# First feed-forward part of a decoder layer: two plain column tiles instead of four, two more pairs of tiles by Strassen's scheme

## The chip, the cores and the metric

The kernel runs on one core of one Trainium2 chip. The metric is the device time of one execution in microseconds (us); before, the median of three timed runs is 1045.75 us (1045.68 to 1053.85). The engines are called as in the profile: PE (matrix products), PEld (its weight loads), DVE (vector), ACT (scalar, activation functions), POOL (GpSimd), SP (the queue that issues the weight loads from memory).

## The reference, cut to what matters

528 tokens (16 learned ones and 512 of the input) of width 1024 go through a feed-forward part, a token mixer, a second feed-forward part and a last norm. The change touches the first feed-forward part alone:

```
def swiglu(h, w_gate, w_up, w_down):
    return (jax.nn.silu(h @ w_gate) * (h @ w_up)) @ w_down
...
h = h + 0.5 * swiglu(rmsnorm(h, ffn1_norm[layer]), ffn1_w_gate[layer], ffn1_w_up[layer], ffn1_w_down[layer])
```

w_gate and w_up are 1024 x 2816, w_down is 2816 x 1024, all float32.

## The kernel before, in words

**Three products for one.** Every factor is held as a high part (rounded to the fast format of PE) and a low part (what is left), and a product is high x high + high x low + low x high. ACT makes high parts (`hi`, line 1974, of weights; `x_high`, line 2024, of inputs), POOL makes the low parts of plain weights (`lo`, line 1855; the subtractions are all at line 1852, 256 columns in each instruction), DVE those of activations.

**Plain tiles.** The 2816 columns of gate and up are 22 tiles of 128. `GROUPS` (line 49) cuts them into six groups; the first (`PLAIN` tiles) is computed plainly. One product is 8 k-tiles x 3 terms x 2 halves of the tokens = 48 matmuls of 128x264. The first four products (gate and up of tiles 0 and 1) are written out in `first_products` (line 2564; its matmuls stand at line 2578), since they start while the input is still being prepared. The plain tiles 2 and 3 follow, at line 2542. ACT then computes Silu of the gate, DVE multiplies it with up (line 2321), ACT and DVE split the result into ah and al.

**Pairs.** The other tiles go two at a time. For gate and for up of two tiles, the weights and the input are taken as 2 x 2 blocks and seven products are formed instead of eight (`SEVEN`, line 355): w11 x11, s2 t2, s3 t3, s1 t1, w12 x21, w22 t4, s4 x22. s1 to s4 are sums of weight blocks, t1 to t4 sums of input blocks. One of the seven is 4 k-tiles x 3 terms = 12 matmuls of 128x264, at line 2762, so one pair is 84. What a pair needs beforehand:
- the four sums of weights (`sums`, line 2243, on DVE) from two loaded weight tiles in `raw`, a ring of four buffers;
- high parts of w11, w12, w22 (`hi_w`, line 1983) and of the sums (`hi_s`, line 1994), on ACT; low parts of w11, w12, s2, s1 on POOL (`lo_pair`, line 1860), of w22, s3, s4 on DVE (`low_pair`, line 2259);
- once for all pairs: the sums t1 to t4 on DVE (`x_sums`, line 2292), their high parts on ACT (`x_high`) and their low parts on DVE (`x_low`, line 2284).

Behind the products DVE adds them up out of PSUM (lines 2398 to 2417).

**Down products.** Each group is multiplied with w_down: eight column tiles d, each with as many k-tiles as the group has tiles (`down`, line 2555, matmuls at line 2542 too), and DVE adds each to the residual h (`add_down`, line 2303). The downs of a group stand among the pairs of the next group: one behind the third of the seven products, one behind the seventh (`step_down`, line 2727). In the first feed-forward part all of these share PSUM bank 6, so each waits until `add_down` has taken the one ahead. Of the first group, four downs (`PRE_DOWN`) stand before the first pair.

**What sets the order.** Each engine has its own list of instructions, written out by hand, and semaphores join them. PE's order in the first part (line 2682 on): `first_products`, plain tiles 2 and 3, four downs, then pairs and downs in turn. A place table (`lay_out`, line 92) puts operands into 16 half slots of wh/wxh, wl/wxl and ws/wxs; a load into the ring waits until the low parts of the weights that lay there are made (`load`, line 1718). The second feed-forward part has the same functions with `number` 1.

Of the kernel before, what the change touches and what calls it, by code (L numbers as in the profile page):

```python
# [51 lines left out]
GROUPS = [(0, 4), (4, 2), (6, 4), (10, 4), (14, 4), (18, 4)]  # L52
PLAIN = GROUPS[0][1]

A_TILE = [0, 4, 0, 4, 0, 4]
FFN_UNITS = 2 * FT + KT * len(GROUPS)
# [27 lines left out]
PRE_DOWN = 4  # L84


def step_down_of(g, m, e):

    return (0, PRE_DOWN + 2 * m + e) if g == 1 else (g - 1, 2 * m + e)


def lay_out():
# [13 lines left out]
    def put_ffn(number, u):  # L106

        for v, place in enumerate(([0, 2, 4, 6, 0, 2, 8, 10], [2, 4, 6, 0, 2, 4, 8, 10])[number]):
            put(u + v, place, 2)
        u += 2 * PLAIN  # L110
        for d in range(PRE_DOWN):
            U_DOWN[number, 0, d] = u
            put(u, 12 + d, 1, width=PLAIN * P)
            u += 1
        for g, (_, cnt) in enumerate(GROUPS):
            for m in range(cnt if g else 0):
# [5 lines left out]
                for e in range(2):  # L122
                    of, d = step_down_of(g, m, e)
                    U_DOWN[number, of, d] = u
                    put(u, 14 + e, 1, n + (DOWN_AFTER + 1, 9)[e], width=GROUPS[of][1] * P)
                    u += 1
        last = len(GROUPS) - 1
        for d in range(KT):
            U_DOWN[number, last, d] = u
            put(u, d if d < 6 else 8 + d, 1, width=GROUPS[last][1] * P)  # L130
            u += 1
# [15 lines left out]
PAIRS_IN_FFN = FT - PLAIN  # L147
# [62 lines left out]
def build(nc, x, meta, ffn1, ffn2, mix_norm, w_in, w_a2, b_a, head_norm, w_out, final_norm,  # L210
          cos_t, sin_t, out):
    ctx = ExitStack()
    with ctx:
# [145 lines left out]
        def seven_bank(u, i):  # L359


            n = PAIR_N[u]
            return (7 * (n % PAIRS_IN_FFN) + i + n // PAIRS_IN_FFN) % 6

        def down_bank(g, d, number):
            if g == 0 and d < PRE_DOWN:
                return 2 * d
            if g == len(GROUPS) - 1:
                return 2 * (d % 4)
# [68 lines left out]
        H_FFN = [KT, KT + KT * len(GROUPS) + KT]  # L438
        H_OUT = KT + KT * len(GROUPS)
        H_END = H_FFN[1] + KT * len(GROUPS)  # L440
# [44 lines left out]
        Y_HD = H_FFN[1] + KT * (len(GROUPS) - 1)  # L485
# [1231 lines left out]
        def _(sp):  # L1717
# [24 lines left out]
            def ffn_loads(weights, u0, number):  # L1742
# [4 lines left out]
                for f in range(PLAIN):  # L1747
# [3 lines left out]
                def load_down(g, d):  # L1751
                    f0, cnt = GROUPS[g]
# [3 lines left out]
                for d in range(PRE_DOWN):  # L1756
                    load_down(0, d)
                for g, (f0, cnt) in enumerate(GROUPS):
                    for m in range(cnt if g else 0):
# [3 lines left out]
                        for e in range(2):  # L1763
                            load_down(*step_down_of(g, m, e))
                for d in range(KT):
                    load_down(len(GROUPS) - 1, d)
# [70 lines left out]
        def _(pool):  # L1837
# [52 lines left out]
            def ffn(u0, number, first):  # L1890

                for v in range(first, 2 * PLAIN):
                    lo(u0 + v)
                for d in range(PRE_DOWN):
                    lo(U_DOWN[number, 0, d])
                for g, (_, cnt) in enumerate(GROUPS):
                    for m in range(cnt if g else 0):
                        lo_pair(U_PAIR[number, g, m])
                        for e in range(2):
                            lo(U_DOWN[(number, *step_down_of(g, m, e))])  # L1900
# [3 lines left out]
                for d in range(KT):  # L1904
                    lo(U_DOWN[number, len(GROUPS) - 1, d])
# [67 lines left out]
        def _(act):  # L1973
# [9 lines left out]
            def hi_w(u, second):  # L1983
# [3 lines left out]
                act.wait_ge(w_used, Q_FREE[u])  # L1987
# [27 lines left out]
            def ffn(u0, number, norm):  # L2015
# [12 lines left out]
                def x_high_late(n0, n1):  # L2028

                    act.wait_ge(w_used, Q_USED[u + 2 * PLAIN - 1])  # L2030
# [5 lines left out]
                if number:  # L2036
# [4 lines left out]
                for j in range(PLAIN):  # L2041
                    if number:
                        act.wait_ge(gate_scaled, PLAIN * (number - 1) + j + 1)
                        act.activation(t0[:, tk], t0[:, tk], ACT.Silu).then_inc(silu_done, 1)
                    else:
                        act.wait_ge(w_used, Q_USED[u + 2 * j])
                        if j:
                            act.wait_ge(a_prod, j)
                        act.activation(as_parts(t0[:, tk], norm), psum_parts(4 * (j % 2), norm), ACT.Silu).then_inc(silu_done, 1)
                        if j == 0:  # L2050
                            hi(u + 4)

                    hi(u + 2 * j + 5)
                    if j == PLAIN - 1:
                        hi_w(first, 0)
                        hi_w(first, 1)
                    act.wait_ge(a_prod, PLAIN * number + j + 1)
                    high(t1[:, tk], j)
                    if j < PLAIN - 1:
                        hi(u + 2 * j + 6)  # L2060
                    else:
                        if number:
                            x_high_late(0, 1)
                        hi_s(first)
                    if j == 1:
                        if number:
                            act.wait_ge(xn_done, KT * (number + 1))
                        else:
                            act.wait_ge(xt_done, 4)
                        for name in X_ORDER[number][0:3]:  # L2070
                            x_high(name)
                if number:
                    x_high_late(1, 2)
                    hi(U_DOWN[number, 0, PRE_DOWN])
                    x_high_late(2, 4)
                else:
                    x_high_late(0, 1)
                    hi(U_DOWN[number, 0, PRE_DOWN])
                hd += KT * (len(GROUPS) - 1)

                last = len(GROUPS) - 1
                steps = [(g, m) for g in range(1, last + 1) for m in range(GROUPS[g][1])]
                for (g, m), after in zip(steps, steps[1:] + [None]):
# [3 lines left out]
                    hi(U_DOWN[(number, *step_down_of(g, m, 1))])  # L2087
# [784 lines left out]
```

## Time and profile before

| what | value |
|---|---|
| median of three timed runs | 1045.75 us (1045.68 to 1053.85) |
| span of the profiled execution, first to last instruction | 1044.6 us |
| PE busy | 1033.1 us (99%), 7723 matmuls recorded |
| DVE, POOL, ACT busy | 782.0, 659.5, 471.6 us |
| mean granted clock of PE | 0.997 of full speed |

A time in the text such as "at 38.31" is microseconds from the start of the span of the profiled execution. What lies around the span is 1.15 us, if that execution took the median time; a change of the span is carried over to the median one for one. "Busy" PE is the time in which its pipeline holds matmuls; the pace is read from the chain of waits, where a stretch has its length and its count of instructions.

### The profile page before, as it was taken

What the parts mean: (1) busy time and instruction counts of PE and PEld (TensorE: products, weight loads), DVE (VectorE), ACT (ScalarE), POOL (GpSimd) and SP (SyncE); (2) the same over time, 40 slices, a digit from 0 to 9 for tenths busy, and PEclk for the clock granted to TensorE, in tenths of its full rate; (3) what the DMA queues carried; (4) which work ended last, traced back from release to release, by engine and by line L of the source; (5) the groups of instructions that cost most, each with busy time, mean ns of one, the idle gap of its engine ahead of it and who ended that gap; (6) DMA issues with size and microseconds to landing.
All of it is one profiled execution on the core that took longest, in us unless ns stands there. A gap on an engine that the chain in (4) does not pass through costs nothing.

```text
span 1044.6 us, 20236 instructions
## 1 busy us (share of the span) xinstructions
PE 1033.1 (99%) x7723; PEld 958.0 (92%) x7723; DVE 782.0 (75%) x1271; ACT 471.6 (45%) x766; POOL 659.5 (63%) x751
## 2 busy tenths in 40 slices
PE   9999999999999999999999999999999999999997
PEld 8999999999999999889878787778899999999997
DVE  7647897677676588699875584578999977777835
ACT  6433444334343354562455527444444443443335
POOL 6956787787686367269821304456887877866840
PEclk9999999999999999999999999999999999999999
DMA  7333342333432444345311102222333434334322
GB/s 209 101 98 97 97 112 82 112 96 97 111 94 80 122 118 116 83 117 149 90 33 41 42 21 63 79 71 81 84 101 103 122 107 112 101 92 111 92 61 81
DMA packets 178403, 98.73 MB, mean 95 GB/s; under 512 B 6787, under 2 KB 175798, under 8 KB 178310
## 3 DMA queue, kind: packets, MB, share of 16 engines
q1 hardware_dynamic: 178208, 97.38, 33.3%
q8 instruction: 61, 1.00, 0.4%
q14 instruction: 32, 0.26, 0.1%
q10 hardware_dynamic: 102, 0.08, 0.0%
HBM read 91.18 MB, written 2.10 MB: 89 GB/s over the span
## 4 chain that ended last, share of the span: by engine, by line
PE 93%; DVE 2%; ACT 1%; issue 1%; POOL 1%; DMA 1%; SPq 0%; DVEq 0%; ACTq 0%; POOLq 0%
PE ps L2542 44%; PE ps L2762 34%; PE ps L610 4%; PE ps L2578 2%; PE ps L799 1%; PE ps L748 1%; PE ps L778 1%; PE ps L916 1%; DMA xin<-in_x 1%; PE ps L957 0%; POOL wl L1852 0%; PE ps L691 0%; DVE mask L1404 0%; PE ps L811 0%; PE ps L595 0%
## 5 line engine op out<-in xcount | busy, mean ns | idle before, releaser
L1852 POOL TENSOR_TENSOR wl<-raw,wh 128x256 fp32r<-128x256 f32 x292 | 250.5, 892 | 198.6 <-ACT wh L1981 162.6
L1852 POOL TENSOR_TENSOR wxl<-raw,wxh 128x256 fp32r<-128x256 f32 x240 | 231.3, 989 | 140.5 <-ACT wxh L1981 140.0
L2542 PE MATMUL ps<-ah,wxh 128*128 128x264 f32 (+2 forms) x464 | 123.2, 319 | 0.3 <-POOL wxl L1852 0.3
L2542 PE MATMUL ps<-ah,wxl 128*128 128x264 f32 (+2 forms) x464 | 123.0, 318 | 0.0
L2542 PE MATMUL ps<-al,wxh 128*128 128x264 f32 (+2 forms) x464 | 122.8, 318 | 0.0
L2542 PE MATMUL ps<-xh,wh 128*128 128x264 f32 (+3 forms) x432 | 121.6, 333 | 0.2 <-DVE pja L1498 0.2
L2542 PE MATMUL ps<-xh,wl 128*128 128x264 f32 (+3 forms) x432 | 117.5, 323 | 0.0
L2542 PE MATMUL ps<-xl,wh 128*128 128x264 f32 (+3 forms) x432 | 117.4, 323 | 0.0
L2762 PE MATMUL ps<-xh,wh 128*128 128x264 f32 (+1 forms) x360 | 102.0, 283 | 0.0
L2762 PE MATMUL ps<-xl,wh 128*128 128x264 f32 (+1 forms) x360 | 101.9, 283 | 0.0
L2762 PE MATMUL ps<-xh,wl 128*128 128x264 f32 (+1 forms) x360 | 101.5, 282 | 0.0
L2307 DVE SCALAR_TENSOR_TENSOR h<-ps,h 128x528 f32<-128x528 f32 (+1 forms) x88 | 60.8, 693 | 53.2 <-PE ps L2542 53.1
L1981 ACT ACTIVATE wxh<-raw 128x512 fp32r<-128x512 f32 (+2 forms) x88 | 53.4, 607 | 72.2 <-PE ps L2542 72.1
L2542 PEld LDWEIGHTS ps<-ah,wxl 128*128 128x128 f32 x464 | 77.1, 188 | 6.3
L2542 PEld LDWEIGHTS ps<-ah,wxh 128*128 128x128 f32 x464 | 77.1, 188 | 5.3 <-POOL wxl L1852 0.5
L2542 PEld LDWEIGHTS ps<-al,wxh 128*128 128x128 f32 x464 | 77.2, 188 | 4.8
L2542 PEld LDWEIGHTS ps<-xh,wh 128*128 128x128 f32 (+1 forms) x432 | 72.6, 189 | 9.6 <-issue 2.6
L2542 PEld LDWEIGHTS ps<-xh,wl 128*128 128x128 f32 (+1 forms) x432 | 72.4, 189 | 5.7
L2542 PEld LDWEIGHTS ps<-xl,wh 128*128 128x128 f32 (+1 forms) x432 | 72.5, 189 | 4.4 <-issue 0.2
L1852 POOL TENSOR_TENSOR wl<-ws,wh 128x256 fp32r<-128x256 f32 x72 | 67.3, 967 | 9.5 <-ACT wh L1999 9.5
L2022 ACT ACTIVATE ah<-ubuf 128x528 fp32r<-128x528 f32 (+1 forms) x36 | 23.0, 640 | 110.6 <-DVE ubuf L2415 100.0
L2762 PEld LDWEIGHTS ps<-xh,wh 128*128 128x128 f32 x360 | 67.8, 188 | 0.5
(324 smaller groups left out, 2935.0 us busy)
## 6 DMA issues: line engine op xcount, KB each, us to landing
raw<-in_ffn_w_gate SPq DMA_DIRECT2D x44, 512.0 KB, 4.1
raw<-in_ffn_w_up SPq DMA_DIRECT2D x44, 512.0 KB, 4.1
raw<-in_ffn_w_down SPq DMA_DIRECT2D x80, 256.0 KB, 2.8
raw<-in_w_in SPq DMA_DIRECT2D x28, 512.0 KB, 4.3
raw<-in_w_out SPq DMA_DIRECT2D x8, 512.0 KB, 3.4
xin<-in_x SPq DMA_DIRECT2D x4, 512.0 KB, 5.7
raw<-in_ffn_w_down SPq DMA_DIRECT2D x16, 128.0 KB, 2.2
out<-xin SPq DMA_DIRECT2D x4, 512.0 KB, 3.5
```

The lines of the kernel that those rows point to most:

```text
L610: return pe.matmul(ps[:, bank, :], ww[:, slot, k * 256 + dd * P:k * 256 + (dd + 1) * P], rr[:, tile, META:TOK], start=(starts and k == 0 a ...
L748: pe.matmul(ps[0:w, qk_bank(n), 0:main_keys(b)], pjb[e:e + HD, pair, s:s + w], pjb[e:e + HD, 4 + pair, 0:main_keys(b)], start=True, stop=T ...
L778: mm = pe.transpose(ps[0:wc, 4 + t % 2, c * w:(c + 1) * w], lg[0:w, n % 4, sc:sc + wc], ident[0:w, 0:w])
L799: mm = pe.matmul(o[HD * e:HD * (e + 1), :], dv[0:wc, c, (hd + e) * HD:(hd + e + 1) * HD], pt[0:wc, (n + e) % 3, c * w:(c + 1) * w], start= ...
L916: mm = pe.matmul(ps[:, lv_bank(g) + e, c:c + 64], x, x.rearrange("p (m a b) -> p m a b", a=2, b=LEVELS[g - 1])[:, :, 1, :], start=True, st ...
L1852: op = pool.tensor_tensor(dst[:, part], src[:, part], high[:, part].bitcast(F32), ALU.subtract)
L1981: act.activation(places(0, PLACE[u], c)[:, 0:n], raw[:, slot, 0:n], ACT.Copy).then_inc(w_hi, c)
L2022: act.activation(ah[:, j, tk], src, ACT.Copy).then_inc(a_hi, 1)
L2307: dve.scalar_tensor_tensor(out=as_parts(h[:, d, tk], norm), in0=psum_parts(bank, norm), scalar=0.5, in1=as_parts(h[:, d, tk], norm), op0=A ...
L2542: mm = pe.matmul(ps[0:m, bank + a, 0:width], places(lo, PLACE[u], -(-WIDTH[u] // HALF_UNIT))[:, k * P:k * P + m], r[:, tile, t:t + width], ...
L2578: mm = pe.matmul(ps[:, 2 * v + a, 0:width], places(lo, PLACE[u + v], 2)[:, k * P:(k + 1) * P], (xl if low_x else xh)[:, k, t:t + width], s ...
L2762: mm = pe.matmul(ps[:, seven_bank(v, i), 0:w], places(lo, at_p[wn], 1)[:, k * P:(k + 1) * P], x_operand(xlo, xn_, w, number)[:, k, :], sta ...
```

## The change

`GROUPS`, `PLAIN` and `PRE_DOWN` get an entry for each feed-forward part. The second part keeps its own. In the first part:
- the groups are 2, 4, 4, 4, 4, 4 tiles instead of 4, 2, 4, 4, 4, 4: tiles 2 and 3 become a pair of gate and a pair of up. There are 20 pairs instead of 18, and two plain tiles, all of them in `first_products`;
- no down stands before the first pair; the eight downs of the first group (two k-tiles each) stand among the four pairs of the second group;
- the plain tiles lie in half slots 8 to 15, the first pair in 0 to 6, which nothing has used before it;
- ACT, DVE and PE get a new order and new waits around the first pair.

The diff, cut to the core (what is left out hands `number` to the tables):

```diff
-GROUPS = [(0, 4), (4, 2), (6, 4), (10, 4), (14, 4), (18, 4)]
-PLAIN = GROUPS[0][1]
+GROUPS = [[(0, 2), (2, 4), (6, 4), (10, 4), (14, 4), (18, 4)], [(0, 4), (4, 2), (6, 4), (10, 4), (14, 4), (18, 4)]]
+PLAIN = [groups[0][1] for groups in GROUPS]
...
-PRE_DOWN = 4
+PRE_DOWN = [0, 4]
...
-        for v, place in enumerate(([0, 2, 4, 6, 0, 2, 8, 10], [2, 4, 6, 0, 2, 4, 8, 10])[number]):
+        for v, place in enumerate(([14, 12, 10, 8], [2, 4, 6, 0, 2, 4, 8, 10])[number]):
...
+                def plain_act_1():
+
+                    hi_w(first, 0)
+                    hi_w(first, 1)
+                    act.wait_ge(xt_done, 4)
+                    x_high("t2")
+                    x_high("t3")
+                    act.wait_ge(w_used, Q_USED[u])
+                    act.activation(as_parts(t0[:, tk], norm), psum_parts(0, norm), ACT.Silu).then_inc(silu_done, 1)
+                    hi_s(first)
+                    x_high("t1")
+                    hi(U_DOWN[0, 0, 0])
+                    act.wait_ge(a_prod, 1)
+                    high(t1[:, tk], 0)
+                    act.wait_ge(w_used, Q_USED[u + 2])
+                    act.activation(as_parts(t0[:, tk], norm), psum_parts(4, norm), ACT.Silu).then_inc(silu_done, 1)
+                    act.wait_ge(a_prod, 2)
+                    high(t1[:, tk], 1)
+                    x_high_late(0, 1)
...
                     x_sums(True)
                     x_sums(False)
-                    for j in range(PLAIN):
...
+                    sums(U_PAIR[number, 1, 0])
+                    x_low("t2")
+                    plain_product(0)
+                    low_pair(U_PAIR[number, 1, 0])
+                    x_low("t3")
+                    x_low("t1")
+                    plain_product(1)
+                    x_low("t4")
...
                     pe.wait_ge(h_done, hd + KT * g + d - number)
+                    if (number, g, d) == (0, 0, 0):
+                        pe.wait_ge(a_prod, 2)
...
                             elif (g, m) == (1, 0) and number == 0:
-                                pe.wait_ge(h_done, hd + 1 + i // 2)
+                                if i in (0, 4):
+                                    pe.wait_ge(silu_done, 1 + i // 4)
+                                elif i in (2, 3):
+                                    pe.wait_ge(a_prod, i - 1)
```

How the lists of two engines change at the place between `first_products` and the first pair. In these rows t (t01) holds Silu and its product, xqh/xql and xh/xl are the high and low parts of t1 to t4, ws the weight sums, ubuf and pbuf hold products of pairs. ACT, from the high part of the fourth plain weight tile on, before:

```order
L1981 ACTIVATE wh<-raw 128x1024 [waits w_in_slot3]
L2049 ACT_TABLE_LOAD
L2049 ACTIVATE t<-ps 128x528 [waits w_used]
L1981 ACTIVATE wh<-raw 128x1024 [waits w_used,w_in_slot0]
L1981 ACTIVATE wh<-raw 128x1024 [waits w_used,w_in_slot1]
L2022 ACTIVATE ah<-t 128x528 [waits a_prod]
L1981 ACTIVATE wxh<-raw 128x1024 [waits w_in_slot2]
L2049 ACTIVATE t<-ps 128x528 [waits a_prod,w_used]
```

and in the changed kernel:

```order
L1982 ACTIVATE wxh<-raw 128x1024 [waits w_in_slot3]
L1994 ACTIVATE wh<-raw 128x1024 [waits w_in_slot0]
L1991 ACTIVATE wh<-raw 128x512 [waits w_in_slot1]
L2028 ACTIVATE xqh<-xn 128x1056 [waits xt_done]
L2028 ACTIVATE xqh<-xn 128x1056
L2047 ACT_TABLE_LOAD
L2047 ACTIVATE t<-ps 128x528 [waits w_used]
L2001 ACTIVATE wh<-ws 128x1024 [waits s_done] x2
L2028 ACTIVATE xqh<-xn 128x1056
L1982 ACTIVATE wxh<-raw 128x256 [waits w_used,w_in_slot2]
L2024 ACTIVATE ah<-t 128x528 [waits a_prod]
L2054 ACTIVATE t<-ps 128x528 [waits w_used]
```

The table load and the first Silu stood right behind the plain weights; now the first pair's high parts and two high parts of input sums, which wait for `x_sums`, stand ahead of them, and the high parts of the weight sums behind them.

DVE, from the last of the four input sums on, before:

```order
L2298 TENSOR_TENSOR xn<-xn 128x4x264 [waits xt_done]
L2321 TENSOR_TENSOR t<-t,ps 128x528 [waits w_used,silu_done]
L2282 TENSOR_TENSOR al<-t,ah 128x528 [waits a_hi,a_prod]
L2321 TENSOR_TENSOR t<-t,ps 128x528 [waits a_lo,w_used,silu_done]
L2282 TENSOR_TENSOR al<-t,ah 128x528 [waits a_hi,a_prod]
L2287 TENSOR_TENSOR xql<-xn,xqh 128x1056 [waits xq_hi] x3
```

and in the changed kernel:

```order
L2311 TENSOR_TENSOR xn<-xn 128x4x264 [waits xt_done]
L2265 TENSOR_TENSOR ws<-raw 128x512 [waits w_in_slot1,w_in_slot0]
L2266 TENSOR_TENSOR ws<-raw 128x512
L2268 TENSOR_TENSOR ws<-ws,raw 128x512 [waits s_done]
L2270 TENSOR_TENSOR ws<-raw,ws 128x512 [waits s_done]
L2300 TENSOR_TENSOR xql<-xn,xqh 128x1056 [waits xq_hi]
L2330 TENSOR_TENSOR t<-t,ps 128x528 [waits w_used,silu_done]
L2295 TENSOR_TENSOR al<-t,ah 128x528 [waits a_hi,a_prod]
L2277 TENSOR_TENSOR wl<-raw,wh 128x512 [waits w_hi]
L2283 TENSOR_TENSOR wl<-ws,wh 128x1024 [waits s_done,w_hi]
L2300 TENSOR_TENSOR xql<-xn,xqh 128x1056 [waits xq_hi] x2
```

The four weight sums of the first pair stand directly behind the input sums, and the first activation's low part now stands ahead of the low parts of the pair's weights and of t3 and t1.

## Rows read from the trace of the kernel before

**Rows 1.** The page, busy time of each engine, share of the span, instructions.

```profile
PE 1033.1 (99%) x7723; PEld 958.0 (92%) x7723; DVE 782.0 (75%) x1271; ACT 471.6 (45%) x766; POOL 659.5 (63%) x751
```

**Rows 2.** Chain that ended last, in time order: start, length, work (x matmuls).

```profile
14.58 23.73 PE ps L2578 x192
38.31 35.13 PE ps L2542 x288
...
105.65 4.39 PE ps L2762 x36
...
117.34 1.46 PE ps L2542 x12
```

**Rows 3.** Waits of PE in the whole span: total, times, longest (us).

```profile
PE ps L2788 <- POOL ident L1841: 1.6, 1, 1.6
PE ps L701 <- ACT gb L1138: 0.5, 1, 0.5
```

**Rows 4.** Timeline of DVE, 31 to 35: start, length, instruction [idle before <- releaser].

```profile
31.16 1.68 DVE L2298 TENSOR_TENSOR xn<-xn 128x1056 f32<-128x1056 f32 x1
32.76 0.69 DVE L2321 TENSOR_TENSOR t<-t,ps 128x528 f32<-128x528 f32 x1
34.23 1.17 DVE L2282 TENSOR_TENSOR al<-t,ah 128x528 fp32r<-128x528 f32 x1 [0.78 <-ACT ah L2022]
```

**Rows 5.** Timeline of ACT, 20 to 97.

```profile
20.50 1.28 ACT L2049 ACT_TABLE_LOAD   x1
28.68 0.61 ACT L2049 ACTIVATE t<-ps 128x528 f32<-128x528 f32 x1 [6.89 <-PE ps L2578]
...
33.48 0.65 ACT L2022 ACTIVATE ah<-t 128x528 fp32r<-128x528 f32 x1 [1.73 <-DVE t L2321]
...
40.21 3.02 ACT L2026 ACTIVATE xqh<-xn 128x1056 fp32r<-128x1056 f32 x3
...
65.93 2.01 ACT L1999 ACTIVATE wh<-ws 128x1024 fp32r<-128x1024 f32 x2 [2.71 <-DVE ws L2255]
...
96.96 0.42 ACT L1981 ACTIVATE wxh<-raw 128x256 fp32r<-128x256 f32 x1 [1.50 <-PE ps L2542]
```

**Rows 6.** Timeline of ACT around another table load, 633 to 637.

```profile
633.49 1.18 ACT L1244 ACTIVATE pjb<-ps 32x512 f32<-32x512 f32 x2
634.68 1.28 ACT L1280 ACT_TABLE_LOAD   x1
635.98 1.06 ACT L1280 ACTIVATE cs<-cs 128x1024 f32<-128x1024 f32 x1
```

**Rows 7.** Timeline of POOL: low parts of weights, 30 to 70.

```profile
30.32 7.78 POOL L1852 TENSOR_TENSOR wl<-raw,wh 128x256 fp32r<-128x256 f32 x8 [0.32 <-ACT wh L1981]
...
67.14 2.84 POOL L1852 TENSOR_TENSOR wl<-ws,wh 128x256 fp32r<-128x256 f32 x4 [5.80 <-ACT wh L1999]
```

**Rows 8.** Timeline of DVE around the first pair, 63 to 73.

```profile
63.95 0.68 DVE L2252 TENSOR_TENSOR ws<-raw 128x512 f32<-128x512 f32 x1
...
69.74 0.79 DVE L2264 TENSOR_TENSOR wl<-raw,wh 128x512 fp32r<-128x512 f32 x1
70.45 1.21 DVE L2270 TENSOR_TENSOR wl<-ws,wh 128x1024 fp32r<-128x1024 f32 x1
...
72.20 1.24 DVE L2287 TENSOR_TENSOR xl<-xn,xh 128x1056 fp32r<-128x1056 f32 x1
```

**Rows 9.** Timeline of DVE in a pair between short downs, 106 to 115.

```profile
106.31 1.22 DVE L2252 TENSOR_TENSOR wxs<-raw 128x512 f32<-128x512 f32 x1
...
114.42 0.69 DVE L2307 SCALAR_TENSOR_TENSOR h<-ps,h 128x528 f32<-128x528 f32 x1
```

**Rows 10.** Loads, 0 to 80: issues with size and time to landing; below, one issue of SP's queue.

```profile
raw<-in_ffn_w_gate SPq DMA_DIRECT2D x6, 512.0 KB, 4.6
...
18.39 0.37 SPq L1728 DMA_DIRECT2D raw<-in_ffn_w_up  x1
```

**Rows 11.** Busy time by stretch: length, PE, PEld, DVE, ACT, POOL (instructions), PEclk, DMA share, GB/s.

```profile
1041.00:1045.00 4.00, 0.00 (x0) 0.00 (x0) 0.00 (x0) 0.00 (x0) 0.00 (x0) 0.64 0.66 262
```

More of the change, by code:

```diff
@@ L1746, in ffn_loads @@
                 down_v = w_down.rearrange("(k p) d -> p k d", p=P)
-                for f in range(PLAIN):
+                for f in range(PLAIN[number]):
                     for e, v in enumerate((gate_v, up_v)):
@@ L2040, in ffn @@
                     hi(u + 4)
-                for j in range(PLAIN):
-                    if number:
-                        act.wait_ge(gate_scaled, PLAIN * (number - 1) + j + 1)
+                    for j in range(PLAIN[1]):
+                        act.wait_ge(gate_scaled, j + 1)
                         act.activation(t0[:, tk], t0[:, tk], ACT.Silu).then_inc(silu_done, 1)
[L2045 to L2062, printed above, removed]
+                        hi(u + 2 * j + 5)
+                        if j == PLAIN[1] - 1:
+                            hi_w(first, 0)
+                            hi_w(first, 1)
+                        act.wait_ge(a_prod, PLAIN[0] + j + 1)
+                        high(t1[:, tk], j)
+                        if j < PLAIN[1] - 1:
+                            hi(u + 2 * j + 6)
+                        else:
@@ L2072, in ffn @@
+                    x_high_late(1, 2)
+                    hi(U_DOWN[number, 0, PRE_DOWN[1]])
+                    x_high_late(2, 4)
                 if number:
-                    x_high_late(1, 2)
-                    hi(U_DOWN[number, 0, PRE_DOWN])
-                    x_high_late(2, 4)
-                else:
[L2077 to L2082, printed above, removed]
+                    plain_act_2()
+                else:
+                    plain_act_1()
@@ L2083, in ffn @@
+                hd += KT * (N_GROUPS - 1)
+                last = N_GROUPS - 1
+                steps = [(g, m) for g in range(1, last + 1) for m in range(GROUPS[number][g][1])]
                 for (g, m), after in zip(steps, steps[1:] + [None]):
@@ L2370, in ffn @@
                     add_down(0, 3)
-                else:
-                    add_down(0, 0)
-                    low_pair(U_PAIR[number, 1, 0])
-                    add_down(0, 1)
-                    x_low("t4")
-                    for d in range(2, PRE_DOWN):
-                        add_down(0, d)
-                last = len(GROUPS) - 1
-                steps = [(g, m) for g in range(1, last + 1) for m in range(GROUPS[g][1])]
+                last = N_GROUPS - 1
+                steps = [(g, m) for g in range(1, last + 1) for m in range(GROUPS[number][g][1])]
                 for (g, m), after in zip(steps, steps[1:] + [None]):
@@ L2694, in ffn @@
                     first_products(u)
-                    for j in range(2, PLAIN):
+                    for j in range(2, PLAIN[0]):
                         for e in range(2):
@@ L2699, in ffn @@
                             product(u + 2 * j + e, 4 * (j % 2) + 2 * e, P, xh, xl, KT, norm=norm)
-                for j in range(PLAIN if number else 0):
+                for j in range(PLAIN[1] if number else 0):
                     bank = 4 * (j % 2)
@@ L2711, in ffn @@
                     product(u + 2 * j + 1, bank + 2, P, xh, xl, KT, norm=norm)
-                tiles = list(range(PLAIN))
-                for k0, k1, ds in ((0, PLAIN - 1, range(3)), (PLAIN - 1, PLAIN, range(3)), (0, PLAIN, range(3, PRE_DOWN))):
+                tiles = list(range(PLAIN[number]))
+                early = PRE_DOWN[number]
+                for k0, k1, ds in ((0, len(tiles) - 1, range(min(3, early))), (len(tiles) - 1, len(tiles), range(min(3, early))),
+                                   (0, len(tiles), range(3, early))):
                     for d in ds:
@@ L2780, in ffn @@
                                 pe.wait_ge(h_done, hd + KT * last + d - 3)
-                        down(v, down_bank(last, d, number), order[last], norm, k0, k1, ft + GROUPS[last][0] if d == 0 else None)
+                        down(v, down_bank(last, d, number), order[last], norm, k0, k1, ft + GROUPS[number][last][0] if d == 0 else None)
             pe.wait_ge(consts, 2)
```

142 lines of the change are left out of this document (68 added, 74 removed).

## The prediction, made before the changed kernel ran

> **What bounds the kernel now.** First the page's busy times: PE is busy in 99% of the span, the next engine, DVE, in 75% [rows 1]. Whoever wants less time must take matmuls away or leave PE with no gap it does not have. Then the chain of waits in order of time: from 14.58 on, the first feed-forward part is one unbroken run of PE pieces; `first_products` takes 192 matmuls, and behind it 288 matmuls (the plain tiles 2 and 3, and four downs) last 35.13 us [rows 2], that is 0.122 us each. Then the waits of PE: beside the first one, of 1.6 us ahead of any work, no group of them is over 0.5 us [rows 3]. So PE waits nowhere in this part, and anything that makes it wait is a loss in full. Last the timelines of DVE, ACT and POOL between 20 and 70, which show when the operands of the first pair are ready now.
>
> `first_products` ends at 38.31 [rows 2], and the first pair starts 35 us later. In these 35 us ACT, DVE and POOL prepare it. The change takes this cover away: PE is at the pair at 38.31.
>
> **What is removed and added on PE.** Two plain tiles were 4 products x 48 = 192 matmuls; now a gate pair and an up pair are 2 x 7 x 12 = 168. That is 24 fewer, 24 x 0.122 = 2.93 us saved. The downs stay 8 x 22 k-tiles x 6 = 1056 matmuls, in another split. PE is the bound, so this gain is sure if PE never waits. POOL makes as many low parts as before (four plain weight tiles of four instructions, or two pairs of eight), only earlier; the loads are the same bytes in nearly the same order. The second feed-forward part and the mixer keep their lists and shift as a whole. All of these I cost at nothing: PE covers them, and they were covered before with POOL at 63% and ACT at 45%.
>
> **What the first pair waits for.** I follow the new lists with durations of before. Up to 32.84, where the fourth input sum on DVE ends [rows 4], nothing differs but the two loads of the first pair; the second is issued at 18.39 and lands 4.6 us later [rows 10], so at 23.0, in time, and ACT makes the parts of w11, w12 and w22 while it would have been idle. POOL's first four low parts of the pair are half of the eight that took 7.78 us from 30.32 [rows 7], so ready at 34.3.
>
> ACT now waits for all four input sums. From 32.87: high parts of t2 and t3 at 1.0 us each (three took 3.02) to 34.85; the table load, 1.28, to 36.15; the Silu, 0.61, to 36.75; the high parts of s2, s1 and of s3, s4, 1.0 each (2.01 for two), to 37.75 and 38.75; t1 to 39.7; a weight of 256 columns (0.42, overlapping) to 40.0; the high part of the first activation, 0.65, to 40.7 [rows 5]. Before, the load stood at 20.50 and the Silu at 28.68, in idle time [rows 5]; now both lie in the chain that releases the pair.
>
> DVE makes the four weight sums behind the input sums (0.68 each alone, 1.2 beside POOL [rows 8, 9]), to 36.2, then t2's low part, to 37.5, and the first product, 0.69, to 38.2. Then it stands in front of the low part of the first activation until ACT has its high part: 40.75. Everything behind is late with it: 0.7 for this low part, 0.79 for w22, 1.21 for s3 and s4, 1.24 for t3 [rows 8], each overlapping the next by some 0.08, so 3.6 us, to 44.35.
>
> PE with these times, one of the seven being 4.39/3 = 1.46 us [rows 2]:
> - w11 x11 from 38.31 to 39.77. s2 t2 needs the low part of s2 from POOL: 37.75 + 2.84 for four [rows 7] = 40.6. A wait of 0.8.
> - s3 t3 could start at 42.1, and t3's low part is there at 44.35. A wait of 2.3, then to 45.85.
> - The first down needs the second activation's low part: t1's low part (1.2) and the product bring DVE to 46.2; from the start of a product to the start of its low part it is 1.47 (32.76 to 34.23 [rows 4]), and that takes 0.7, so 47.7. Half of the down's 12 matmuls run in front of it; it ends at 48.45, not at 47.3. A wait of 1.1.
>
> Sum of the first waits: 4.2 us. Then four of the seven follow without a wait, to 54.3 (48.45 + 4 x 1.46), where the second down waits for PSUM bank 6, that is for `add_down` of the first. DVE reaches this so: t4's high part on ACT from 46.8 to 47.85, its low part to 49.05, then the weight sums of the next pair, its low parts and three additions, then `add_down`. In a pair between short downs this stretch goes from 106.31 to 114.42 + 0.69 [rows 9], 8.8 us. So 57.85, a wait of 3.5 us. If the four sums ran without POOL beside them, at 0.68 instead of the 1.22 of the row, it would be 2 us less, and a wait of 1.5. I take 3.5, since POOL gets the next pair's high parts at 49.1 and works beside the sums as it does in the row. From then on the pair's stretch has room: in the row, `add_down` ends at 115.1 and the down that needs it starts at 117.34 [rows 2, 9], 2.2 us to spare in each pair, so I count no third wait.
>
> **The sum.** 4.2 + 3.5 - 2.9 = 4.8 us. The span goes from 1044.6 to 1049.4, the median from 1045.75 to 1050.55, say 1050.6. A measurement of this kernel can tell about 1% (10.5 us) from no change, so this forecast is "within 1%", slower by sign. Bounds: without any wait -2.9. Upper end: the low parts of t3 and t1 at the 1.68 that another subtraction of 1056 columns took beside POOL [rows 4] instead of 1.24, which adds 0.9, so +5.7.
>
> **A rule weighed against a row.** The trace prices a switch of tables at the load alone: at 634.68, right at the end of the activation ahead of it (633.49 + 1.18), and the next one starts at 635.98, behind 1.28 us [rows 6]. The Trainium skill, page "ScalarE: Activation LUTs", section "What ACT_TABLE_LOAD costs", says that a switch costs the load and in addition a drain of about 1.38 us. By it the whole ACT chain from the Silu on would be an estimated 1.4 us later, and the sum +6.2; here the trace disagrees.
>
> **The rivals.**
> - *All is hidden.* If ACT and DVE were some 5 us earlier, so that no product waits, the change gives its matmuls: -2.9, 1042.8 us. For it: POOL's and ACT's work on w11, w12 and w22 is early, and the wait of 3.5 us rests on the price of one row. Against it: the input sums end at 32.84 whatever ACT does, and between this and s3 t3 lie a dozen steps one behind another.
> - *Only the first waits stay.* DVE gets to `add_down` before PE is through with the seven (POOL late, sums at 0.68, additions early): 4.2 - 2.9 = +1.3, 1047.1 us. For it the 0.68 of rows 8; against it row 106.31.
> - *The clock falls in a wait.* Over the last 4 us, without a matmul, the granted clock was 0.64 of full speed [rows 11], so an idle PE is taken down to the lower of its two levels, 1.2 GHz. The waits forecast here (2.3 and 3.5 us) are longer than any of before [rows 3]. If matmuls behind one ran at 1.2 GHz, each would cost another 0.122; with 48 of them the loss passes 10.5 us (4.8 + 5.9), and with one whole pair (84) it is 4.8 + 10.2 = 15.0, 1061 us. Against it: PE has long dense work on both sides of each wait. The Trainium skill, page "TensorE: Matmul & The Clock Gate", section "HAM oscillation — how this bites in real kernels", tells of kernels in which waits between dense stretches let the clock fall again and again; no matmul of this trace shows it.
>
> **How the numbers follow.** Chances: the forecast with both waits, give or take 2 us, 0.62; only the first waits 0.17; all hidden 0.10; the clock 0.05; other losses up to 10 us 0.06 (a third wait because the loads of the third pair come late, the dearer prices above). The range reaches from the hidden case to 4.4 us over the forecast: 1042.5 to 1055.0. Faster by over 1% needs more than all that is removed: 0.01. Slower by over 1% is the clock case: 0.05. Within 1%: 0.94.
>
> **What would show it right or wrong.** In the profile of the changed kernel: waits of PE at the lines of the seven products and of the down between 39 and 58 us, on POOL's low part of s2, on DVE's low part of t3, on the second activation's low part, and on `add_down`, some 8 us in all; the first Silu at about 36.2 behind a table load; a DVE idle for 2 to 3 us ahead of the first activation's low part; no wait of PE from 60 us to the mixer; and 24 matmuls fewer. It is wrong if PE goes from `first_products` through the first two pairs without a gap, if a later pair waits as well, or if the granted clock is below 1.00 behind a wait.

## Result and profile after

The changed kernel takes 1051.89 us (median of 20 runs, 1050.59 to 1058.05), the kernel before 1048.66 us on the same chips (20 runs, 1044.84 to 1053.89): a ratio of 1.0037, 95% interval 1.0021 to 1.0053. It is slower by about 3.9 us (0.0037 of 1048.66; 2.2 to 5.6 by the interval), within the 1% band. Forecast were 4.8 us more. The sum is right; the way to it is partly another.

The page, with the counts that answer to [rows 1]:

```profile
PE 1035.0 (99%) x7699; PEld 960.0 (91%) x7699; DVE 800.6 (76%) x1295; ACT 475.3 (45%) x772; POOL 669.1 (64%) x751
```

24 matmuls fewer, as counted, and DVE has 18.6 us more to do. Waits of PE (total, times, longest); the two in the first feed-forward part are:

```profile
PE ps L2778 <- POOL wl L1853: 3.9, 1, 3.9
...
PE ps L2554 <- DVE h L2320: 0.4, 1, 0.4
```

The timeline of PE at these two places (start, length, instruction, wait ahead of it and its releaser):

```profile
40.77 0.28 PE L2778 MATMUL ps<-xh,wl 128*128 128x264 f32 x1
44.97 0.59 PE L2778 MATMUL ps<-xqh,wh 128*128 128x264 f32 x1 [3.92 <-POOL wl L1853]
45.35 0.42 PE L2778 MATMUL ps<-xql,wh 128*128 128x264 f32 x1
45.57 0.42 PE L2778 MATMUL ps<-xqh,wl 128*128 128x264 f32 x1
...
50.41 0.61 PE L2554 MATMUL ps<-ah,wxh 128*128 128x264 f32 x2
...
58.46 0.48 PE L2554 MATMUL ps<-ah,wxh 128*128 128x264 f32 x2 [0.38 <-DVE h L2320]
```

The first wait is for the low part of s2. Behind it the matmuls start 0.22 us apart, not 0.122. The windows show why (length, PE, PEld, DVE, ACT, POOL, then PEclk):

```profile
41.00:45.00 4.00, 0.08 (x2) 0.04 (x1) 4.00 (x3) 0.00 (x0) 4.00 (x4) 0.88 0.70 199
45.00:50.40 5.40, 5.40 (x24) 5.40 (x25) 4.42 (x5) 3.67 (x6) 3.35 (x3) 0.50 0.28 73
...
38.00:62.00 24.00, 19.66 (x136) 19.06 (x135) 21.56 (x23) 9.64 (x17) 20.37 (x18) 0.86 0.39 105
```

The granted clock is 0.50 (1.2 GHz) over 5.4 us behind the wait: the 24 matmuls from 44.97 to 50.41 take 5.44 us instead of 2.93. In the 24 us of the last row DVE is busy for 21.56; before it was for 8.42:

```profile
38.00:62.00 24.00, 24.00 (x199) 24.00 (x198) 8.42 (x8) 8.99 (x13) 17.68 (x21) 1.00 0.35 100
```

The chain of waits, answering to [rows 2], runs through DVE's list here, not through PE:

```profile
42.64 3.39 DVE xql L2300 x2
46.03 0.62 DVE t L2330
...
49.50 1.23 DVE wxs L2265
50.73 1.14 DVE wxs L2266
51.87 1.16 DVE wxs L2268
...
57.62 0.70 DVE h L2320
...
58.46 1.70 PE ps L2554 x12
60.15 4.38 PE ps L2778 x36
```

`add_down` ends at 58.32 and the second down starts. PE's 3.9 us of wait and 2.5 us of slow clock lie beside this chain: without them PE would only have stood here instead, as b_pool and a_warm show below. The timeline of POOL, answering to [rows 7]:

```profile
20.86 14.13 POOL L1853 TENSOR_TENSOR wxl<-raw,wxh 128x256 fp32r<-128x256 f32 x8 [2.62 <-ACT wxh L1982]
34.96 4.30 POOL L1853 TENSOR_TENSOR wl<-raw,wh 128x256 fp32r<-128x256 f32 x4
39.21 5.70 POOL L1853 TENSOR_TENSOR wl<-ws,wh 128x256 fp32r<-128x256 f32 x4
```

That of ACT, answering to [rows 5]:

```profile
30.99 2.06 ACT L2028 ACTIVATE xqh<-xn 128x1056 fp32r<-128x1056 f32 x2 [7.79 <-DVE xn L2311]
33.07 1.28 ACT L2047 ACT_TABLE_LOAD   x1
34.37 0.61 ACT L2047 ACTIVATE t<-ps 128x528 f32<-128x528 f32 x1
```

POOL is busy without a pause from 20.86 to 44.9 and late. ACT's load and Silu lie in the chain as forecast, but 1.8 us earlier than the 34.85 and 36.15 of the forecast: in this execution the input sums end at 30.96 and not at 32.84, though its first matmul stands at 15.53 and not at 14.58.

### The profile page after: what moved, and what is told of

Same layout as the page of the kernel before. It is cut to its first block, busy times and chain, and to the rows that moved or that the text cites. A ratio compares the mean times of both kernels' runs of the same rounds, so it can differ in the third digit from the quotient of the medians.

```text
span 1050.2 us, 20243 instructions
## 1 busy us (share of the span) xinstructions
PE 1035.0 (99%) x7699; PEld 960.0 (91%) x7699; DVE 800.6 (76%) x1295; ACT 475.3 (45%) x772; POOL 669.1 (64%) x751
## 4 chain that ended last, share of the span: by engine, by line
PE 89%; DVE 5%; ACT 2%; issue 2%; POOL 1%; DVEq 0%; ACTq 0%; POOLq 0%
PE ps L2554 42%; PE ps L2778 35%; PE ps L611 4%; PE ps L800 1%; PE ps L749 1%; PE ps L779 1%; PE ps L917 1%; PE ps L2829 1%; DVE xn L2486 1%; PE ps L958 0%; POOL wl L1853 0%; DVE xl L2491 0%; PE ps L692 0%; PE ps L2804 0%; DVE mask L1405 0%
## 5 line engine op out<-in xcount | busy, mean ns | idle before, releaser
L1853 POOL TENSOR_TENSOR wl<-raw,wh 128x256 fp32r<-128x256 f32 x272 | 232.4, 887 | 197.0 <-ACT wh L1982 161.1
L1853 POOL TENSOR_TENSOR wxl<-raw,wxh 128x256 fp32r<-128x256 f32 x252 | 249.6, 1015 | 144.7 <-ACT wxh L1982 144.4
L2554 PE MATMUL ps<-xh,wh 128*128 128x264 f32 (+3 forms) x400 | 115.0, 336 | 0.2 <-DVE pja L1499 0.2
L2554 PE MATMUL ps<-xl,wh 128*128 128x264 f32 (+3 forms) x400 | 111.0, 326 | 0.0
L2554 PE MATMUL ps<-xh,wl 128*128 128x264 f32 (+3 forms) x400 | 111.0, 326 | 0.0
L2778 PE MATMUL ps<-xh,wh 128*128 128x264 f32 (+1 forms) x380 | 107.8, 284 | 0.0
L2778 PE MATMUL ps<-xl,wh 128*128 128x264 f32 (+1 forms) x380 | 107.6, 283 | 0.0
L2778 PE MATMUL ps<-xh,wl 128*128 128x264 f32 (+1 forms) x380 | 107.1, 282 | 0.0
L1853 POOL TENSOR_TENSOR wl<-ws,wh 128x256 fp32r<-128x256 f32 x76 | 73.9, 1002 | 3.7 <-ACT wh L2001 3.7
L2554 PEld LDWEIGHTS ps<-xh,wl 128*128 128x128 f32 (+1 forms) x400 | 67.5, 189 | 5.7
L2778 PEld LDWEIGHTS ps<-xl,wh 128*128 128x128 f32 x380 | 71.5, 188 | 0.4
```

The lines of the kernel that those rows point to most:

```text
L1853: op = pool.tensor_tensor(dst[:, part], src[:, part], high[:, part].bitcast(F32), ALU.subtract)
L2554: mm = pe.matmul(ps[0:m, bank + a, 0:width], places(lo, PLACE[u], -(-WIDTH[u] // HALF_UNIT))[:, k * P:k * P + m], r[:, tile, t:t + width], ...
L2778: mm = pe.matmul(ps[:, seven_bank(v, i), 0:w], places(lo, at_p[wn], 1)[:, k * P:(k + 1) * P], x_operand(xlo, xn_, w, number)[:, k, :], sta ...
```

## The experiments

The accounts go by the **length of the first part**: from the first matmul of `first_products` to the first of the 240 that end the part, in the one profiled execution of each kernel. The changed kernel gives 338.15 in both of its profiles. The rest of the kernel adds noise of its own: a piece of 318 matmuls in the mixer takes 45.9 us in some executions and 44.3 in others, of the same kernel. "Listed" is the sum of the waits that the profile lists in this part.

| kernel | from | to | length | listed | time over before (95%) |
|---|---|---|---|---|---|
| before | 14.58 | 348.11 | 333.53 | 0 | 1 |
| changed | 15.53 | 353.68 | 338.15 | 4.3 | 1.0037 (1.0021 to 1.0053) |
| after_again | 15.76 | 353.91 | 338.15 | 4.2 | 1.0035 (1.0015 to 1.0055) |
| a_warm | 14.55 | 356.05 | 341.50 | 4.0 | 1.0060 (1.0042 to 1.0079) |
| c_early | 14.57 | 351.91 | 337.34 | 5.1 | 1.0016 (1.0001 to 1.0032) |
| ac_both | 14.54 | 351.91 | 337.37 | 1.9 | 1.0036 (1.0020 to 1.0052) |
| b_pool | 15.91 | 355.46 | 339.55 | 5.7 | 1.0055 (1.0035 to 1.0075) |
| s_silu | 15.53 | 353.65 | 338.12 | 4.3 | 1.0042 (1.0022 to 1.0062) |
| sc | 14.72 | 352.08 | 337.36 | 5.2 | 1.0022 (0.9999 to 1.0045) |
| d_full | 14.57 | 352.96 | 338.39 | 4.1 | 1.0029 (1.0010 to 1.0047) |
| cover | 14.64 | 353.77 | 339.13 | 0 | 1.0058 (1.0040 to 1.0076) |
| dve_less | 14.69 | 349.83 | 335.14 | 3.6 | 0.9998 (0.9983 to 1.0013) |
| pool_less | 15.94 | 349.93 | 333.99 | 2.1 | 1.0008 (0.9989 to 1.0027) |

The first matmul stands at 14.54 to 14.72 in some kernels (an early start) and at 15.53 to 15.94 in others (a late start). The late start itself, about 1 us, is in the time and not in the length, and the work of POOL and DVE ahead of the first pair falls differently in the two. So two kernels are compared with most right where they start alike.

**Fill the first gap: a_warm.** 16 small matmuls without use keep PE at work between the first two products.

```diff
+    if (number, g, m, i) == (0, 1, 0, 1):
+        for _ in range(16):
+            pe.matmul(ps[:, 1, 0:P], ones[:, :], ident[:, :], start=True, stop=True)
```

> The changed kernel, with 16 small matmuls into a free PSUM bank behind the first product of the first pair, to keep PE's clock up over its 3.9 us gap. Measure: from the start of the first pair to the start of the second, 20.7 us in the changed kernel, 13.2 without any wait. Theory 1 (two limits side by side: PE arrives at the second down at 57.9 because of the gap and the half rate, DVE's add_down arrives at 58.3 by itself): the granted clock stays 1.00, the seven products end some 2.5 to 3.2 us earlier, and the second down then waits 3 us or more on add_down; the stretch stays at 20.7 within 0.6, the time against before stays at +0.3 to +0.5%. Theory 2 (the gap and the slow clock are the loss): the stretch falls by 2.5 us, to 18.2, the time by 0.25%.

The first gap is gone; the wait goes to the second place, and the matmuls behind it are slow (timeline of PE in a_warm; x2 are two matmuls):

```profile
58.41 0.78 PE L2554 MATMUL ps<-ah,wxh 128*128 128x264 f32 x2 [3.43 <-DVE h L2320]
58.99 0.64 PE L2554 MATMUL ps<-al,wxh 128*128 128x264 f32 x2
```

The down starts at 58.41, as it did at 58.46, although there is no gap of PE ahead of it. 3.43 us is the 3.5 us of the forecast. Behind it 24 matmuls take 5.4 us, in the changed kernel 3.0, and nothing hides that: a_warm is 3.35 us longer than the changed kernel, about 1 us of it by the earlier start.

**Take the last step early: c_early.** `add_down` of the first down stands ahead of the weight sums of the second pair.

```diff
+    if first_step:
+        add_down(0, 0)
     if after:
         sums(U_PAIR[(number, *after)])
...
-    add_down(*step_down_of(number, g, m, 0))
+    if not first_step:
+        add_down(*step_down_of(number, g, m, 0))
```

> The changed kernel, with DVE's add_down of the first down moved ahead of the weight sums of the second pair. Theory 1: PE is not there before 57.9 anyway, so the wait of 0.4 us at the second down goes and no more; the stretch of 20.7 us falls by 0.4 to 0.6; the second pair may wait up to 2 us for its weight sums, which are later now; time against before +0.3 to +0.6%. Theory 3 (add_down alone sets the loss): the stretch falls by 3 us or more. Theory 2: as theory 1.

The length is 0.8 us less than the changed kernel's, but c_early starts early and the changed kernel late. The edit alone is seen between a_warm and ac_both below, which start alike. The timeline of PE in c_early, its five waits, of which none is on `add_down`:

```profile
40.88 0.39 PE L2782 MATMUL ps<-xqh,wh 128*128 128x264 f32 x1 [1.10 <-POOL wl L1853]
44.94 0.36 PE L2782 MATMUL ps<-xqh,wh 128*128 128x264 f32 x1 [2.33 <-issue]
46.88 0.48 PE L2558 MATMUL ps<-ah,wxh 128*128 128x264 f32 x2 [0.24 <-DVE t L2330]
48.16 0.51 PE L2558 MATMUL ps<-ah,wxh 128*128 128x264 f32 x2 [0.33 <-DVE al L2295]
59.08 0.39 PE L2782 MATMUL ps<-xqh,wxh 128*128 128x264 f32 x1 [1.12 <-POOL wxl L1853]
```

The first four are the forecast's waits on s2, on t3 and on the second activation. The fifth is new: the second pair's s2. POOL has it at 59.02 (timeline of POOL in c_early), hardly later than in the changed kernel (58.98); but PE now comes to the second pair at 56.34 and not at 59.99, and stands there.

```profile
19.61 10.38 POOL L1853 TENSOR_TENSOR wxl<-raw,wxh 128x256 fp32r<-128x256 f32 x8 [1.25 <-ACT wxh L1982]
37.92 2.90 POOL L1853 TENSOR_TENSOR wl<-ws,wh 128x256 fp32r<-128x256 f32 x4 [2.21 <-ACT wh L2001]
48.65 6.17 POOL L1853 TENSOR_TENSOR wxl<-raw,wxh 128x256 fp32r<-128x256 f32 x5 [6.67 <-ACT wxh L1982]
54.78 4.24 POOL L1853 TENSOR_TENSOR wxl<-wxs,wxh 128x256 fp32r<-128x256 f32 x4
```

Behind the longest of the five, 2.33 us, the granted clock stays at 1.00 (windows of c_early):

```profile
44.94:47.00 2.06, 1.82 (x13) 1.63 (x14) 1.68 (x2) 0.35 (x1) 0.00 (x0) 1.00 1.17 324
```

ac_both is a_warm and c_early together.

> Both edits together: PE kept warm over the gap, and add_down early. Theory 1: now both limits are moved, and the stretch from the first to the second pair falls by 3 us, to 17.7 (16.5 to 18.5), though each edit alone gave 0.6 or less; some of it may come back as a wait of up to 2 us in the second pair, whose weight sums are later. Theory 2: 2.5 us, as much as the warm clock alone. Theory 3: as much as the early add_down alone.

Its length is c_early's: the filler only replaces waits. Beside a_warm, which has the same filler and the same start, the early `add_down` takes 4.1 us off (341.50 to 337.37).

**POOL in another order: b_pool.** POOL makes w11, s2, w12, s1 and tells each, so that s2 is there sooner.

```diff
+    low(places(1, at_p["w11"], 1), w11[:, 0:HALF_UNIT], places(0, at_p["w11"], 1), 1)
+    pool.wait_ge(s_done, 4 * (PAIR_N[u] + 1))
+    pool.wait_ge(w_hi, q + 5)
+    low(places(1, at_p["s2"], 1), s2[:, 0:HALF_UNIT], places(0, at_p["s2"], 1), 1)
...
```

> The changed kernel, with POOL's low parts of the first pair in the order w11, s2, w12, s1 (instead of w11, w12, s2, s1), each released by itself, so that s2 is ready two POOL subtractions earlier and s1 is awaited only by its own product. Theory 1: the gap of 3.9 us shrinks to below 1; then the third product waits for DVE's low part of t3 until about 44.9 and the first down for the second activation's until 48.1; the clock stays up or falls for less; the second down waits on add_down, still at 58.3; the stretch stays at 20.7 within 0.6. Theory 2: gap and slow clock both go, the stretch falls by 4 to 6 us, and the time comes down to before's or below.

The wait of 3.9 us on POOL is gone; 2.26 on t3 and 3.42 on `add_down` stand in its place, and behind both the matmuls are 0.22 us apart (timeline of PE in b_pool):

```profile
44.84 0.56 PE L2789 MATMUL ps<-xqh,wh 128*128 128x264 f32 x1 [2.26 <-issue]
58.84 0.78 PE L2563 MATMUL ps<-ah,wxh 128*128 128x264 f32 x2 [3.42 <-DVE h L2329]
```

Both kernels start late, and the second down starts equally long behind the first matmul in both: 58.84 - 15.91 = 58.46 - 15.53 = 42.93 us. So the gap on POOL did not hold it back. b_pool is 1.4 us longer, since its second fall of the clock lies behind the wait on `add_down`, where nothing hides it.

The expectations measure from the first matmul of the first pair to that of the second: 20.68 us in the changed kernel, 23.04 in a_warm, 18.18 in c_early, 18.19 in ac_both, 22.13 in b_pool. Theory 1 asked for 20.7 within 0.6 in a_warm and b_pool and for 0.4 to 0.6 less in c_early, and missed all three. ac_both lies in its range, but c_early does too without the filler. What it says of the second down holds; what it left out is the clock behind that wait, the two kinds of start and POOL's 59.0.

**Is the changed kernel's start its own? after_again**, the changed kernel once more, without an edit.

> The changed kernel as it is, beside the other three of this call. Two theories of where its loss lies. T-row (the prediction's steps): its late first product (15.5 instead of 14.55) was one way in which an execution can start, and in an execution that starts at 14.55 PE waits as forecast: about 1.1 on s2's low part, 2.3 on t3's, 0.6 on the second activation's, 3.4 on add_down. T-own: the late start belongs to this kernel, its single wait of 3.9 us on POOL comes again. Time by both: 1.003 to 1.005 of the kernel before.

It starts late again and waits 3.9 us on POOL again. That speaks for T-own; but a_warm, c_early and cover, with the same lists up to there, start early, and what decides it stays open. The changed kernel was not seen in an early start.

**Silu early: s_silu, sc.** The load and the first Silu go ahead of ACT's wait for the input sums; sc is this with c_early.

```diff
+    act.wait_ge(w_used, Q_USED[u])
+    act.activation(as_parts(t0[:, tk], norm), psum_parts(0, norm), ACT.Silu).then_inc(silu_done, 1)
     act.wait_ge(xt_done, 4)
     x_high("t2")
     x_high("t3")
-    act.wait_ge(w_used, Q_USED[u])
-    act.activation(as_parts(t0[:, tk], norm), psum_parts(0, norm), ACT.Silu).then_inc(silu_done, 1)
```

> The table load and the first Silu stand ahead of ACT's wait for the input sums, all else as in the changed kernel. T-chain (a step of the prediction: load and Silu, 1.28 + 0.61, lie in the chain that releases DVE and through it the pair and add_down): DVE's low part of the first activation starts some 1.9 us earlier, about 37, add_down ends near 56.4 instead of 58.3, and the time is 1.5 to 2 us less than the changed kernel's. T-share (DVE and POOL slow one another, and the sum of their work ends the stretch whatever ACT does): add_down moves by less than 0.5, the time by less than 0.5 us.

> Silu early as in s_silu, and add_down of the first down moved ahead of the weight sums of the second pair, as in c_early. T-chain: the wait on t3's low part shrinks from 2.3 to about 0.4, the wait on add_down is gone, what is left is about 1.1 on POOL's s2 and 1 to 2 on the second pair's weight sums, which come 0.7 later: 2 to 3.5 us of waits in all, minus 2.9 us of matmuls: about the time of the kernel before (0.999 to 1.001). T-share: what add_down gives back, the second pair's sums take, so the time stays at that of c_early, 1.0016 of before, or above.

Neither gains: 338.12 and 338.15, 337.36 and 337.34. The timeline of ACT in sc shows it:

```profile
28.82 0.61 ACT L2044 ACTIVATE t<-ps 128x528 f32<-128x528 f32 x1 [4.39 <-PE ps L2594]
33.02 2.06 ACT L2028 ACTIVATE xqh<-xn 128x1056 fp32r<-128x1056 f32 x2 [3.58 <-DVE xn L2311]
36.53 2.01 ACT L2001 ACTIVATE wh<-ws 128x1024 fp32r<-128x1024 f32 x2 [1.45 <-DVE ws L2268]
```

The 1.9 us won turn into a wait of 1.45 for DVE's weight sums. T-chain falls: this step of the forecast's chain had a second one of nearly the same length beside it, DVE's weight sums. The numbers are those of T-share, but its reason is not shown by them.

**All repairs at once: d_full.**

Of its edits these show DVE's new order:

```diff
     x_low("t2")
     plain_product(0)
-    low_pair(U_PAIR[number, 1, 0])
+    low_pair(U_PAIR[number, 1, 0], 2)
     x_low("t3")
+    plain_low(0)
+    plain_product(1)
     x_low("t1")
-    plain_product(1)
+    plain_low(1)
+    dve.tensor_tensor(x21, x21, x22, ALU.subtract).then_inc(xt_done, 1)
     x_low("t4")
```

> Everything that the traces show as late is moved: Silu early; DVE makes the fourth input sum, which only the fifth product needs, behind the second activation's low part, and the weight sums, t2's low part and the first product before the low parts of s3, s4 and t3; POOL makes w22's low part instead of DVE and tells s2 and s1 apart; add_down of the first down ahead of the second pair's sums. T-chain: waits of 1 to 1.5 us are left of 7.5, and the time is 1.5 us less than before (0.998 to 0.999). T-share: POOL has 512 columns more and DVE fewer, the two slow one another as before, 3 us or more of waits stay, 1.000 or above. That the removed matmuls give nothing at all would be shown by a kernel with no waits and a time not under that of before.

All three waits that it has, 1.76, 0.52 and 1.83 us, are shorter than c_early's longest, but its first part is 1 us longer. T-chain asked for 1 to 1.5 us of waits and 0.998 to 0.999 of the time; 4.1 us and 1.0029 are what T-share asked for. The windows of d_full (PEclk is the third number from the end) behind the first and the last:

```profile
44.00:46.00 2.00, 2.00 (x12) 2.00 (x12) 2.00 (x3) 0.00 (x0) 1.05 (x1) 0.55 0.00 0
...
68.00:70.00 2.00, 0.66 (x4) 0.69 (x5) 2.00 (x4) 0.00 (x0) 2.00 (x3) 0.93 1.14 330
70.00:72.00 2.00, 2.00 (x11) 2.00 (x10) 1.93 (x5) 0.64 (x1) 0.55 (x1) 0.50 0.81 205
```

The clock falls behind both. The last wait (67.5 to 69.3, on `add_down` again, now in the third step) is the forecast's "third wait": the third pair's weights are issued at 55.14 and 55.60, once DVE has made the low part of the second pair's w22, and DVE takes them up at 60.89.

**How much cover is missing: cover.** a_warm's edit with `range(39)` in place of `range(16)`.

> The changed kernel with 39 small matmuls of no use (9.1 us at the pace of 3.73 us for 16) ahead of the second product of the first pair. T-cover: all that the change costs is that the work ahead of the first pair is late by 7.5 to 8.5 us, once; with 9.1 us of cover PE waits nowhere, the clock stays at 1.00, and the first part lasts 333.5 - 2.9 + 9.1 = 339.7 us from its first matmul to its last group of downs, about 1.006 of before in time. T-late: something behind the first pair (loads of the third pair, additions) costs on its own; waits of over 0.5 us come again behind 60 and the time is above 1.007.

No wait is listed in the first part, and the granted clock is 1.00 from 38 to 72 us. The chain of waits of cover:

```profile
14.64 23.75 PE ps L2590 x192
38.39 1.46 PE ps L2781 x12
39.84 8.71 PE ps L2758 x78
48.55 2.93 PE ps L2781 x24
51.48 1.45 PE ps L2554 x12
52.93 5.85 PE ps L2781 x48
58.78 1.46 PE ps L2554 x12
60.24 4.38 PE ps L2781 x36
```

(The trace counts two instructions for each filler.) From the start of the filler, at 39.68, to the next real matmul, at 48.31, are 8.63 us. 339.13 - 8.63 = 330.5: 3.0 us less than before, and the 24 matmuls are worth 2.93. T-cover holds: the gain is there in full, and all that eats it is that the preparation is late, once. What a kernel loses by that is its length less 330.6 (333.53 - 2.93): 7.5 us for the changed one, where the forecast had 4.2 + 3.5 = 7.7.

**Less work on DVE or on POOL.**

Both start from c_early; the first edit is dve_less (in `x_low`; the products read the high part), the second pool_less (in `lo_pair`).

```diff
+    if number == 0 and name != "t4":
+        dve.sem_inc(xq_lo, 1)
+        return
...
+    if u == U_PAIR[0, 1, 0]:
+        few(places(1, at_p["w11"], 2), raw[:, u % RING, :], places(0, at_p["w11"], 2))
...
+        few(places(1, at_p["s2"], 2), places(2, at_p["s2"], 2), places(0, at_p["s2"], 2))
+        return
```

> c_early with DVE's low parts of t2, t3 and t1 left out: the products s2 t2, s3 t3 and s1 t1 read the high part in place of the low one, so the third term of these products is another number; matmuls, waits and all other work are the same. Theory T-dve: DVE, without a pause from 26 to 58 but for one of about 1.9, sets when PE gets on, and each us taken from it comes back: 1.2 + 2.4 us are gone, so t3's product waits about 0.4 instead of 2.3, the second activation is 2.4 to 3.5 earlier, the second pair's wait of 1.1 is gone, 1.5 to 2 us of waits are left, and the time is 2.5 to 3.5 us less than that of c_early and under that of before (0.998 to 0.9995). Theory T-pool: POOL's low parts and the loads behind them set the pace; waits of the same sum come back on POOL or on the loads and the time is that of c_early, 1.0016.

> c_early with POOL's low parts of w11, w12, s2 and s1 of the first pair cut to 32 columns each (the products read the high part instead); all else is the same. T-share: POOL's work beside DVE is what makes DVE's instructions dear, so without these eight the weight sums take 0.7 instead of 1.22, DVE is 2 us or more earlier at every step behind them, the wait on s2 is gone, and the time is 2 to 3.5 us less than c_early's. T-act: in an execution that starts at 14.55 the high part of the first activation on ACT (input sums, table load, Silu, sums' high parts) comes no earlier, so DVE only pauses longer ahead of its low part, t3's low part moves by under 1 us and the time by 1 us at most.

dve_less is 2.2 us shorter than c_early, where T-dve asked for 2.5 to 3.5 and T-pool for none; 3.6 us of waits are left, where T-dve had 1.5 to 2. Behind the first product DVE now stands still (timeline of DVE in dve_less):

```profile
37.04 0.70 DVE L2333 TENSOR_TENSOR t<-t,ps 128x528 f32<-128x528 f32 x1
40.77 0.71 DVE L2295 TENSOR_TENSOR al<-t,ah 128x528 fp32r<-128x528 f32 x1 [3.04 <-ACT ah L2024]
```

So DVE's list counts, until ACT's chain takes over. pool_less is 3.3 us shorter than c_early, but it is a late start and c_early an early one; from the first matmul to the first input sum are 24.54 - 15.94 = 8.6 us here and 26.00 - 14.57 = 11.4 there, so part of the 3.3 is the start. T-share had the weight sums at 0.7 us; they still take 1.11 to 1.23, since POOL's eight plain subtractions lie beside them until 35.40. Behind that w22's low part takes 0.68 us on DVE, without POOL beside it, and 1.22 in the changed kernel, which starts late too. The intervals of the three ratios overlap. How POOL and DVE share the loss is left open.

## Why the prediction was right, and where it was not

- **24 matmuls, -2.93 us**: right. 7699 for 7723, and -3.0 by the filler.
- **The loss lies between 39 and 60 us**: right. The changed kernel has no wait of this part behind it, and one filler takes all of it away. The late start, about 1 us ahead of 39, is beside it and was not forecast.
- **The first waits (0.8, 2.3, 1.1)**: right, the last one half as long, for an execution that starts at 14.57 (1.10, 2.33, 0.24 + 0.33 in c_early). In the profiled execution of the changed kernel the step that failed is "s2 t2 needs the low part of s2 from POOL: 37.75 + 2.84 = 40.6": it came at 44.9. Its first term, POOL done with w11 and w12 at 34.3, was 39.2, since the eight instructions ahead took 14.13 us and not the 10.38 of the kernel before; and s2 and s1 took 5.70, not 2.84. In c_early, with the same lists up to there, the same steps took 10.38 and 2.90. The 2.90 lie beside a DVE that stands idle for 1.87 us of them; in the changed kernel DVE is busy in all of the 4.00 us from 41 to 45. So the price of a row holds in one of these executions and is half of what the other shows.
- **`add_down` at 57.85, a wait of 3.5 us**: right; it ended at 58.32, and the wait was 3.43 and 3.42 in a_warm and b_pool. In the changed kernel it is 0.4, since PE arrives late. In the forecast's sum PE goes on at 57.85 whatever the first waits are, so the mis-sized step on POOL and the slow clock behind it did not change the sum. That the number fits is luck in part: in a_warm, where PE meets this wait in full, the clock falls behind it and 2.4 us are lost that the forecast does not have. In the changed kernel the fall came at the first gap, where DVE's chain hid it.
- **Load and Silu in the releasing chain**: wrong as a cause. The times fit an early start (in c_early the load at 34.93 and the Silu at 36.22, forecast 34.85 and 36.15) and are 1.8 us earlier in the changed kernel, but s_silu and sc, each beside a kernel with the same start, gain nothing by their leaving. The price of a table switch holds: from the end of the load, 34.35, to the next activation are 0.02 us, so the drain that the Trainium skill states (page "ScalarE: Activation LUTs", section "What ACT_TABLE_LOAD costs") is not seen here either.
- **The clock in a wait**: given 0.05 and a whole pair at half pace. It came true in small. Behind the wait of 3.9 us 24 matmuls and the start of the next down ran at 1.2 GHz, 2.5 us; they were hidden beside DVE's chain, so the time did not show it. By the mark set ("wrong if the granted clock is below 1.00 behind a wait") this point failed. The Trainium skill, page "TensorE: Matmul & The Clock Gate", section "HAM oscillation — how this bites in real kernels", has such falls behind waits between dense stretches, and the trace agrees: 0.50 behind 3.9 us.
- **The other signs**: the listed waits of the first part are 4.3 us and not some 8, the Silu stands at 34.37 and not at 36.2, and DVE is idle for 0.92 us ahead of the first activation's low part and not for 2 to 3 (1.87 in c_early).

No version that was run beats the kernel before. Three are not told from it by their intervals: sc (0.9999 to 1.0045), and dve_less (0.9983 to 1.0013) and pool_less (0.9989 to 1.0027), which leave work out.

## What to carry to other kernels

Work taken off the engine that bounds a kernel is also cover taken off the others: ask what was prepared under it, and measure with filler how long the cover must be. When two limits end at the same place (here PE's gap with its slow clock, and DVE's list), repairing one gains nothing, and a gap filled early comes back later. Price an instruction from a row in which the engine beside it does what it will do after the change.

## What was not expected of the hardware

- Each wait costs more than is listed: in c_early the five listed make 5.1 us, while the length is 337.34 - 330.6 = 6.7 us over the case without waits (0.4 of it are two small gaps, at 69.7 and 83.0, that are not listed); the matmul line behind a wait lasts 0.36 to 0.51 us there, one matmul or two.
- A fall of the clock does not go by the length of the wait ahead alone: none behind 2.33 us in c_early, one behind 2.26 in b_pool, two in d_full behind 1.76 and 1.83.
- The same eight subtractions on POOL took 10.38 us in one execution (c_early) and 14.13 in another (the changed kernel), with the same lists around them. DVE's eight low parts of the input around the same time took 8.15 us in the first and 5.04 in the second.
